# Three edits to a one-layer hybrid trunk step: modulation pieces, q and k lengths, and the split of experts into solos and pairs

## What was changed

Three edits are made together.

1. The three loads that follow the first in each ring slot are issued ahead of the loads of past rows. Each of the first four modulation pieces gets a PSUM bank of its own, and its rows are copied half by ScalarE and half by VectorE. x is transposed between the pieces, and the parameters too; the past rows are transposed after the first two projected blocks. hT is written by ScalarE (prompt, blocks 0 to 3) and VectorE (sample tokens, and prompt blocks 4 to 7), and the first projection waits for it block by block.
2. The squares of q and k move from VectorE to ScalarE, one block at a time. The sums of squares are taken after the second v block is projected, and the reciprocal and the scaling by it happen before VectorE convolves the last two v blocks. The log decay and the decay sums of the first tile, and the transposes of the RWKV state, come before or beside those blocks; the transposes of the last rows come after the first key products. The loads of the RWKV state and of the delta state change places.
3. N_SOLO goes from 16 to 12: seven ranked experts and the five fixed ones are solos, 52 experts are in pairs, and there are 38 tasks where there were 40.

```diff
-N_SOLO = 16
+N_SOLO = 12
...
+        X_FIRST = [(0, 0), (0, 2), (2, 0), (2, 4), (0, 4), (0, 6)]
+        X_BANK = [0, 2, 7, 3, 5, 6]
...
+            for n in range(RING, 2 * RING):
+                ring_load(n)
             for b in range(RB):
                 load(past_r[...], state_rwkv_shift[0, :, 0, tok(b)], "past_in")
             for b in range(QB):
                 load(past_q[...], ..., "past_in")
-            for n in range(RING, len(RING_SEQ)):
+            for n in range(2 * RING, len(RING_SEQ)):
                 ring_load(n)
...
@@ ScalarE @@
-                for j in range(4):
+                n_rows = 2 if n < N_ADA1 else 4
+                for j in range(n_rows):
...
+            for k in range(4):
+                act.wait_ge(S("x_turned"), k // 2 + 1)
+                f(hT[:, k, 0:SEQ], bank[X_BANK[k // 2]][:, SEQ * (k % 2):SEQ * (k % 2) + SEQ], ACT.Identity, "hT_act",
+                  hold=False, scale=modT[:, 8 + k, 0:1], bias=modT[:, k, 0:1])
...
+            def squared(j):
+                if j == 4:
+                    act.wait_ge(S("bonus_mm"), 1)
+                f(sq[:, j, :], qkv[:, j, 0:T], ACT.Square, "qk_sq", hold=False)
-            for j in range(QB):
+            for j in range(QB - 2):
                 projected(NP_QKV + j)
...
             lengths(2)
-            conv_silu(QB - 2)
+            for j in range(QB - 2, QB):
+                projected(NP_QKV + j)
+                conv_silu(j - 1)
             conv_silu(QB - 1)
...
@@ VectorE @@
-            modulate(0, 0, 8, [0, 2, 3, 4, 6, 7])
+            for i in (2, 3):
...
+                tt(out, src, sc, ALU.mult)
+                tt(out, out, sh, ALU.add, "hT")
+            for k in range(4, KC):
+                dve.wait_ge(S("x_turned"), k // 2 + 3)
+                ts(hT[:, k, 0:SEQ], bank[X_BANK[k // 2 + 2]][:, ...], modT[:, 8 + k, 0:1],
+                   modT[:, k, 0:1], ALU.mult, ALU.add, "hT", hold=False)
...
             for b in range(QB):
-                if b == 9:
+                if b == 8:
                     dve.wait_ge(S("bonus_mm"), 1)
                     cp(bonus[:, :, :], ...)
-                    dve.wait_ge(S("conv_silu"), 8)
-                    tt(sq, qkv[:, 0:8, 0:T], qkv[:, 0:8, 0:T], ALU.mult, "sq")
+                    dve.wait_ge(S("sp_ln"), 1)
...
+                    log_decays(2)
+                if b == 10:
+                    dve.wait_ge(S("len_ev"), 2)
+                    st.do(V.reciprocal(len_rows, len_rows), "len_inv")
+                    for i in range(8):
+                        dve.wait_ge(S("len_all"), PAIRS + i + 1)
+                        stt(qkv[:, i, 0:T], qkv[:, i, 0:T], P ** -0.5 if i < 4 else 1.0, bank[i % 4][:, 0:T],
+                            ALU.mult, ALU.mult, "len_used")
...
@@ TensorE @@
-            project_ring(7, range(3))
-            pe.wait_ge(S("sq"), 2)
+            project_ring(7, range(2))
+            pe.wait_ge(S("qk_sq"), 8)
...
-            project_ring(7, [3])
+            project_ring(7, [2])
             pe.wait_ge(S("len_inv"), 2)
...
+            project_ring(7, [3])
...
+            pe.wait_ge(S("proj_ev"), NP_MG - 1)
+            decay_sums(0, 2)
+            pe.wait_ge(S("proj_ev"), NP_MG)
             pe.wait_ge(S("len_used"), PAIRS + 8)
...
```

More of the change, by code:

```diff
@@ L303, in kind_of @@
             return int(t == 2)
+        Z_BANK = [4, 5, 2, 3]
         UPD_BANK, ZST_BANK = [1, 4, 6, 7], [1, 5, 6, 7]
@@ L337, in ada_bank @@
         def ada_bank(n):
-            return bank[[3, 4, 6][n % 3] if n < N_ADA1 else n % 3]
+            return bank[[3, 5, 6, 1][n] if n < N_ADA1 else n % 3]
         RING_BASE = [len(range(i, N_ADA + len(RING_IN), RING)) for i in range(RING)]
@@ L444, in _ @@
             n_const[0] = st.n["pool_chain"]
-            pool.wait_ge(S("proj_mm"), NP_MG)
+            pool.wait_ge(S("proj_mm"), NP_QKV + 4)
             pool.wait_ge(S("ab_mm"), 1)
@@ L566, in _ @@
                      state_gdn_conv[0, :, :, tok(b)].rearrange("s w c -> (s w) c"), "past_in")
-            for n in range(RING, len(RING_SEQ)):
+            for n in range(2 * RING, len(RING_SEQ)):
                 ring_load(n)
-            sp_.wait_ge(S("proj_mm"), NP_MG)
-            load(Ss, state_gdn[0].rearrange("s h k v -> k s h v"), "gdn_in")
             sp_.wait_ge(S("seq_prep"), PREP_ZRAW)
@@ L577, in _ @@
                          state_rwkv[0, s, h:HB:2].rearrange("b v k -> v b k"), "rwkv_in")
+            sp_.wait_ge(S("proj_mm"), NP_QKV + 8)
+            load(Ss, state_gdn[0].rearrange("s h k v -> k s h v"), "gdn_in")
             for w in range(4):
@@ L755, in mod_rows @@
                     act.wait_ge(S("ada_t"), n - RING + 1)
-                for j in range(4):
+                n_rows = 2 if n < N_ADA1 else 4
+                for j in range(n_rows):
                     rows = slice(32 * j, 32 * j + 9)
                     f(mod_part[rows, n % RING, :], ada_bank(n)[rows, :], ACT.Copy,
-                      "ada_row" if j == 3 else "act_chain", hold=False)
+                      "ada_row" if j == n_rows - 1 else "act_chain", hold=False)
             act.wait_ge(S("pool_chain"), n_ident[0])
@@ L763, in _ @@
                 mod_rows(n)
+            act.wait_ge(S("mod_ev"), 1)
+            for k in range(4):
+                act.wait_ge(S("x_turned"), k // 2 + 1)
+                f(hT[:, k, 0:SEQ], bank[X_BANK[k // 2]][:, SEQ * (k % 2):SEQ * (k % 2) + SEQ], ACT.Identity, "hT_act",
+                  hold=False, scale=modT[:, 8 + k, 0:1], bias=modT[:, k, 0:1])
             load(w2a2[0:64, :], w2[0], "row_in")
@@ L788, in mg @@
                 merge_gates(MG_STEPS.get((q, key), []))
-            act.wait_ge(S("past_ev"), 2)
+            act.wait_ge(S("start_ev"), 5)
             load(par[:, 24:40].rearrange("p (w k) -> p w k", w=2),
@@ L829, in _, with z_turn_ev @@
             f(cum, cum, ACT.Exp, "e_factor")
-            for j in range(QB):
-                projected(NP_QKV + j)
-                if j >= 2:
-                    conv_silu(j - 2)
+            def squared(j):
[3 more added lines that the diff above has]
+            for j in range(QB - 2):
+                projected(NP_QKV + j)
+                for i in ((j - 2, j - 1) if j == 8 else (j - 1,) if j == 9 else (j - 2,)):
+                    if i >= 0:
+                        conv_silu(i)
+                        if i < 8:
+                            act.wait_ge(S("conv_silu"), i + 1)
+                            squared(i)
             lengths(2)
-            conv_silu(QB - 2)
+            for j in range(QB - 2, QB):
+                projected(NP_QKV + j)
+                conv_silu(j - 1)
             conv_silu(QB - 1)
[L838 to L843, removed]
+            def z_turn_ev(i):
                 act.wait_ge(S("z_turned"), i + 1)
-                f(flat(ring, 512, 4096 + 512 * i), bank[4 + i % 4][:, :], ACT.Copy, "z_ev", hold=False)
+                f(flat(ring, 512, 4096 + 512 * i), bank[Z_BANK[i % 4]][:, :], ACT.Copy, "z_ev", hold=False)
+            for i in range(4):
+                z_turn_ev(i)
             for q, t in enumerate(ORDER):
@@ L852, in _ @@
                 f(DT, DT, ACT.Exp, "decay_exp", hold=False)
+                if q == 0:
+                    for i in range(4, 8):
+                        z_turn_ev(i)
+                    for w in range(4):
+                        act.wait_ge(S("last_t"), w + 1)
+                        f(last_out[0:[108, 108, 108, 126][w], tok(w)], bank[w][0:[108, 108, 108, 126][w], 0:P],
+                          ACT.Copy, "last_ev", hold=False)
                 if q == 1:
@@ L1024, in _, with mod_rows @@
             cp(cT[:, :, :], bank[1][:, 0:72].rearrange("p (k r) -> p k r", r=9), "start_ev")
-            dve.wait_ge(S("pool_chain"), n_const[0])
-            dve.wait_ge(S("start_t"), 2)
[L1027 to L1034, removed]
+            def mod_rows(n):
+                dve.wait_ge(S("ada_mm"), n + 1)
+                if n >= RING:
+                    dve.wait_ge(S("ada_t"), n - RING + 1)
+                for j in (2, 3):
+                    rows = slice(32 * j, 32 * j + 9)
+                    cp(mod_part[rows, n % RING, :], ada_bank(n)[rows, :], "start_ev" if j == 3 else None, hold=False)
+            dve.wait_ge(S("pool_chain"), n_ident[0])
+            for n in range(3):
+                mod_rows(n)
+            dve.wait_ge(S("start_t"), 2)
+            cp(par[:, :], bank[1][:, 72:202], "start_ev")
+            mod_rows(3)
             def mod_blocks(src, b0, b1, plus_one):
@@ L1042, in _ @@
             dve.wait_ge(S("ada_t"), N_ADA1)
-            mod_blocks(bank[5], 0, 16, [8])
+            mod_blocks(bank[4], 0, 16, [8])
             def modulate(before, shift, scale, banks, tiles=range(TILES)):
@@ L1061, in modulate @@
                     tt(out, out, sh, ALU.add, "hT")
-            modulate(0, 0, 8, [0, 2, 3, 4, 6, 7])
+            for i in (2, 3):
+                k0 = X_FIRST[i][1]
+                dve.wait_ge(S("x_turned"), i + 1)
```

(123 more changed lines are left out.)

## The program it belongs to

```python
mod = silu(c) @ w_ada + b_ada                 # 6 x 1024 per request, 9 requests
h = x * (1.0 + sc1) + sh1
proj = h @ w_in                               # 29 blocks of 128 columns, then the merge gates
# gated delta branch: conv of width 4 and silu on q, k, v (4 heads each), then
q = _l2norm(q); k = _l2norm(k)                # length of every head's vector
g = -exp(a_log) * softplus(alpha + dt_bias)   # per-head log decay
# ... chunked delta rule; RWKV-7 branch beside it; merge; x = LN(alpha * x + (1 + ga1) * mix)
h2 = x * (1.0 + sc2) + sh2
# MoE: 64 experts of width 256, top 8 of each token, and one shared expert
x = LN(DN_ALPHA * x + (1.0 + ga2) * moe(h2))
```

## Baseline

| | |
|---|---|
| median of 3 runs | 1448.04 us (1446.37 to 1448.91) |
| the profiled execution's own time | 1446.43 us |
| its span | 1444.4 us |
| TensorE matmul busy | 1247.6 us (86%) |
| VectorE busy | 484.5 us (34%) |
| ScalarE busy | 231.1 us (16%) |
| DMA | 319.31 MB, mean 221 GB/s |
| mean granted TensorE clock | 0.907 |

### Profiler output for the unedited kernel

The page is one execution under the profiler, slowest core; times in us unless marked ns, Lnnn a source line. Parts: engine busy times, 40 slices in busy tenths (PEclk is TensorE's granted clock), DMA queues, the critical chain, the costliest instruction groups (busy, mean ns, idle before and its releaser), DMA issues. The chain is left out here.

```text
span 1444.4 us, 18560 instructions
## 1 busy us (share of the span) xinstructions
PE 1247.6 (86%) x7612; PEld 713.0 (49%) x7612; DVE 484.5 (34%) x1135; ACT 231.1 (16%) x451; POOL 132.7 (9%) x179
## 2 busy tenths in 40 slices
PE   3699999968889979978969899998888988898866
PEld 1455546547768659654446454443333443444322
DVE  0333266745445326332264122221111111211018
ACT  2021334130211110110002111111111111111000
POOL 6000000020400000000000111111111111111000
PEclk8799889967799989999979999999999999999988
DMA  9544711040250110043334688999999999999763
GB/s 307 185 175 175 279 42 58 1 93 4 59 147 3 46 48 26 1 164 133 117 124 182 258 311 343 419 424 421 412 408 415 395 399 420 391 393 392 269 268 138
DMA packets 94675, 319.31 MB, mean 221 GB/s; under 512 B 21270, under 2 KB 36202, under 8 KB 68860
## 3 DMA queue, kind: packets, MB, share of 16 engines
q1 hardware_dynamic: 80104, 290.10, 51.6%
q0 software_dynamic: 11520, 25.19, 4.5%
q10 hardware_dynamic: 2964, 2.80, 0.6%
HBM read 306.90 MB, written 27.92 MB: 232 GB/s over the span
## 5 line engine op out<-in xcount | busy, mean ns | idle before, releaser
L2136 PE MATMUL bank<-ring,MT 128*64 128x512 f32 (+1 forms) x608 | 206.0, 654 | 48.2 <-issue 48.2
L2136 PEld LDWEIGHTS bank<-ring,MT 128*64 128x64 f32 (+1 forms) x608 | 71.1, 162 | 162.7 <-issue 162.7
L1582 PE MATMUL bank<-hx,ring 128*128 128x384 f32 x416 | 145.5, 513 | 6.5 <-DVE hx L996 5.5
L1461 DVE SCALAR_TENSOR_TENSOR gate<-zs,slot_gate,bank 128x256 f32<-128x256 f32 x40 | 19.2, 480 | 325.0 <-ACT zs L966 325.0
L1582 PEld LDWEIGHTS bank<-hx,ring 128*128 128x128 f32 x416 | 83.4, 202 | 66.1 <-issue 9.7
L2136 PE MATMUL bank<-qr,MT 128*64 128x512 f32 (+1 forms) x208 | 103.6, 657 | 2.7 <-issue 2.7
L2121 PE MATMUL bank<-inv,qr 128*64 128x512 f32 (+1 forms) x304 | 94.9, 597 | 0.0
L2136 PE MATMUL bank<-hx,MT 128*128 128x512 f32 (+1 forms) x208 | 91.7, 594 | 0.0
L1705 PE MATMUL bank<-hx,ring 128*128 128x384 f32 x256 | 88.9, 506 | 0.0
L498 POOL DMA_INDIRECT MT<-h_rows,slot_ids x40 | 40.8, 1020 | 470.1 <-PE bank L2046 450.3
L2121 PE MATMUL bank<-qr 128*64 128x512 f32 (+1 forms) x208 | 73.0, 596 | 0.6 <-ACT qr L970 0.6
(11 more groups left out here) (408 smaller groups left out, 1722.5 us busy)
## 6 DMA issues: line engine op xcount, KB each, us to landing
ring<-in_we_gate_dram SPq DMA_DIRECT2D x38, 1024.0 KB, 13.2
ring<-in_we_up_dram SPq DMA_DIRECT2D x38, 1024.0 KB, 24.1
inv<-in_we_down_dram SPq DMA_DIRECT2D x38, 1024.0 KB, 22.7
qr<-in_we_down_dram SPq DMA_DIRECT2D x26, 1024.0 KB, 23.7
ring<-in_w_ada_dram SPq DMA_DIRECT2D x12, 2048.0 KB, 14.2
ring<-in_w_in_dram SPq DMA_DIRECT2D x7, 2048.0 KB, 9.1
qr<-in_we_gate_dram SPq DMA_DIRECT2D x13, 1024.0 KB, 15.4
qr<-in_we_up_dram SPq DMA_DIRECT2D x13, 1024.0 KB, 26.6
```

The costliest lines, as they stand in the source:

```text
L1461: V.scalar_tensor_tensor(out=act_t[:, j % 2, :], in0=sil[:, j % 2, :], scalar=slot_gate[:, j % 6:j % 6 + 1], in1=gu_bank(j)[:, DE:2 * DE], ...
L1582: last = mm(bank[4 + n % 4][:, 0:T], ring[:, u, k, tok(c)], hT[:, k, :], start=(k == 0), stop=(k == KC - 1))
L2136: last = mm(two(gu_bank(j)[rows, :]), hgT[:, j % 2, k, rows], gu_w[slot][:, :, k, :], start=(k == 0), stop=(k == KC - 1))
```

## Expected

The prediction took waits between TensorE, ScalarE and VectorE to bound the first 340 us, and the experts' weight stream from about 880 us. Sum: 1448 - 14 - 9 - 2 = 1423 us, range 1411 to 1435.

## Measured

Change in run time: -3.1%.

| | before | after |
|---|---|---|
| median | 1448.47 us (4 runs, 1446.37 to 1449.52) | 1402.78 us (4 runs, 1401.61 to 1404.14) |
| ratio, 95% interval | | 0.9687 (0.967 to 0.9703) |
| span of the profiled execution | 1444.4 us | 1399.9 us |

What follows compares the result with a forecast made beforehand.

Steps and rivals of the forecast that it cites:

- the start: Up to the first projection: fourth modulation piece issued earlier (4 us) and less work behind it (9 to 10 us); 14 us gained.
- the lengths: Lengths of q and k: scaling stays on VectorE, squares leave it, state transposes and decay sums run beside convolutions; 9 us gained.
- The experts: Expert weight stream: DMA full at 411 GB/s, two tasks fewer but the same bytes; 2 us gained.
- The danger named: Experts of rank 12 to 15: over 64 tokens would start a leftover loop of 180 rounds, ending near 5000 us; slower 0.05.

## Review

### Why the prediction was wrong in size, and where

The prediction said faster, by 25 us (1448 to 1423). It was faster by 45.7 us (1402.78, ratio 0.9687, 0.967 to 0.9703), outside the range of 1411 to 1435. The largest part of the gain, and of what the forecast lacked, is the second edit (the traces of before and after give it 18.4 us, the start 17.7): with the lengths of q and k worked out between the v blocks, and nothing else changed, the kernel took 1425.94 us beside 1447.59 before, 21.7 us less, where 9 were forecast. The new start alone gave 16.6 us (1431.04) for a forecast of 14, twelve solos alone 5.9 us (1441.73) for a forecast of 2. The three add up to some 44 us, so no large interaction between them is seen.

**The step that failed: what paces the blocks of q, k and v.** The forecast took 9 us for the lengths, on the reading that the reciprocal and the scaling stay on VectorE and so cost the same wherever they stand. Only the squares (3 us) and VectorE's wait for the decay sums (8.30 us) were counted, and of their 11.3 us it took 9 without giving a reason; TensorE's wait of 11.15 us for the reciprocal, which it names, got no term. That reading holds if VectorE sets the pace. It doesn't: TensorE delivers a block each 5.16 us, and VectorE waited 1.34 us of it. With 1.1 us of extra copies in each of six blocks on VectorE the kernel took 1445.14 us beside 1446.41 (0.9984 to 1.0009). And with the reciprocal and the scaling ahead of the last two v blocks VectorE still waited 4.18 us for the last of them, of which some 2.6 are that block's own slowness (8.08 us on TensorE, 5.43 for the one before it). So work put between the blocks is hidden as far as VectorE's wait there goes, while the same work behind the last block had held TensorE up.

TensorE's own account of the stretch shows the difference. From the end of the tenth of the twelve blocks to VectorE's first read of the decay sums (before: block 5.2, sums of squares 5.3, last block 5.5, wait for the reciprocal 11.1, spreading of the lengths to all rows 11.3, transposes of last rows 0.9, transposes of the RWKV state 6.1, decay sums 2.5, together 47.9 us; after: sums 5.3, block 5.4, spreading 6.0, last block 7.9, decay sums and the end of the last convolution 4.7, together 29.3 us) 18.6 us went. The wait is gone (11.1), the spreading is 5.3 us shorter, and the transposes (7.0) run beside VectorE's last convolution or later. Given back were some 2.5 us in a slower last block and 2.2 at the end, where the last convolution now stands.

Of the 11.1 us wait, 4.0 us had a cause that the forecast didn't see. VectorE's two copies of the last v block took 4.40 us, not the 0.38 of the other blocks, because two fills of GpSimd's (3.51 and 1.38 us) ran just then. With the longer fill moved forward, and the shorter one earlier with it, the copies took 0.38 us, the wait 7.13 us and the kernel 1439.64 us beside 1447.59 (ratio 0.9937, 0.9914 to 0.9961). The Trainium skill, page SBUF — State Buffer, section "SBUF: two separate sides", says that VectorE in some of its modes and GpSimd hold a shared port by turns, each for a whole instruction, while the other is blocked. The trace agrees: the first copy starts at 292.35 us, 0.58 us after the first fill, takes 2.96 us and ends 0.03 us after that fill; the second takes 1.41 us and ends at 296.75, 0.03 us after the second fill (296.72). In the kernel after, the long fill stands at 223.13 us and holds up copies again (3.08 us), but by 243.56 us VectorE has caught up and waits 1.34 us for a block as before.

I expected idle time of TensorE to explain the faster spreading, by way of its clock (granted 0.50 in the spreading before, 1.00 and then 0.75 after), and it did so only in part. With TensorE fed through its wait, and nothing else changed, the spreading fell from 10.60 to 7.72 us and the kernel to 1444.03 us beside 1446.41 (0.9958 to 0.9999). By the trace, idle TensorE cost 2.6 us in that stretch, not 5 to 6.

**The start: right in mechanism, short by a few microseconds.** Forecast were 14 us: 4 from an earlier fourth piece and 10 from less work behind it. The piece's matmuls start 4.2 us earlier (34.08, not 38.25), as counted. From there to the first projection it is 6.8 us in place of 20.4, so 13.6 us went, not 10: the piece's matmuls run at a granted clock of 1.00 (1.90 us), where it was 0.53 before (3.60 us), and the first projection has no long wait for its blocks.

**The experts: the limit was right, the end was not.** DMA runs at 411 to 412 GB/s in the middle of the stream before and after, and the sum allowed only 2 us for two tasks fewer. The split alone gave 5.9 us (0.9951 to 0.9985, which is 2.2 to 7.1 us). What the sum left out is the end of the stream: the last pair's weights are there some 4 us sooner in the kernel after than before, counted from GpSimd's fifth gather of tokens, and 2.2 us sooner with twelve solos alone. In the kernel after, that pair also runs at 0.61 us a matmul, where the kernel before has 1.08 at first (granted clock 1.00 and 0.50); with twelve solos alone it fell to 1.06 as well, so the split is not shown to bring this. Why the slot of the last weights comes free sooner, at the same mean rate, was not tried out; it stays open.

**The danger named did not come about.** The forecast feared that an expert of rank 12 to 15 has more than 64 tokens and starts the loop over leftovers, with the end near 5000 us. At 1402.78 us no such loop ran, so these experts fit into their 64 rows.

### What to carry to other kernels

Before you price work that moves into a pipelined stretch, read which engine paces that stretch: the one that the others wait for in each block. Work on another engine is hidden there up to its wait per block (here 1.1 us were put into a wait of 1.34), and its full chain comes off the path behind the last block, together with the idle time that it causes on the pacing engine. And look at single instructions that take ten times what their twins take (4.40 us for 0.38 here): they can show a collision that no wait names.

### What the runs showed of the hardware

The granted clock of TensorE fell without any wait. In the kernel after, TensorE was busy throughout this stretch (in the first four rows of the stage table its busy time, the first after the length, equals the length; the third figure from the end is the granted clock), and the clock went from 1.00 to 0.50 during the spreading of the lengths, whose products run over 8 rows, and behind it:

```profile
268.90:272.00 3.10, 3.10 (x11) 1.86 (x11) 1.82 (x4) 2.36 (x4) 0.00 (x0) 1.00 0.00 0
272.00:275.00 3.00, 3.00 (x9) 1.23 (x7) 2.06 (x4) 0.00 (x0) 0.00 (x0) 0.75 0.00 0
275.00:279.00 4.00, 4.00 (x7) 2.18 (x8) 3.57 (x10) 0.00 (x0) 0.00 (x0) 0.50 0.00 0
279.00:283.00 4.00, 4.00 (x13) 2.33 (x12) 0.48 (x2) 0.00 (x0) 0.00 (x0) 0.84 0.02 4
283.00:287.50 4.50, 3.94 (x37) 3.70 (x35) 3.48 (x10) 0.96 (x3) 0.00 (x0) 1.00 0.00 0
```

It is back at 1.00 from 283 us on; the v block in between took 8.08 us, while the block ahead of the spreading took 5.43. The same happened when sixteen products filled TensorE's wait in the kernel before: the clock held through them (1.00) and fell in the spreading (0.89, then 0.50). So here filling the wait kept the clock in the wait, but not in what followed. That the 8 rows are the reason was not tried.

Not every VectorE instruction is held up by a fill of GpSimd's. The copies were, in the kernel before and after. But the fill of 1.38 us ran beside the reciprocal in the kernel after (263.73 and 264.22 us), which took 2.54 us as it did without a fill, and with the fills moved forward it ran beside a convolution's six operations (from 287.64 us), which took 2.69 us as in the other blocks.

The same kernel's executions spread by about 9 us here (1442.58 to 1452.05 over 16 runs of the kernel before), which sets what a run can tell: 2 to 3 us need the trace beside the time.
